# Opening of an eight-block transformer kernel: rope tables, grouping of the first transfers and place of the first weight heads changed

### What is the reference?

```python
c_act = jax.nn.silu(c)
for l in range(DEPTH):
    mod = c_act @ w_mod[l] + b_mod[l]                  # 6 x 1024 numbers
    sh_m, sc_m, g_m, sh_f, sc_f, g_f = jnp.split(mod, 6, axis=-1)
    h = rms_norm(x, mix_norm_pre[l]) * (1.0 + sc_m[:, None, :]) + sh_m[:, None, :]
    y = hybrid_mixer(h, positions, w_in[l], ...)       # begins with h @ w_in
    ...
# in hybrid_mixer
cq = rms_norm(cq, q_latent_norm)                       # cq: first 256 columns of h @ w_in
q = rope((cq @ w_q_up).reshape(...), positions)
q_idx = rope((cq @ w_qidx_up).reshape(...), positions)
# in rope
inv_freq = ROPE_THETA ** (-jnp.arange(0, d, 2, dtype=jnp.float32) / d)
ang = positions.astype(jnp.float32)[..., None] * inv_freq
cos = jnp.cos(ang)[:, :, None, :]
sin = jnp.sin(ang)[:, :, None, :]
```

### What was edited?

Two transfers (positions, and the columns of the constants from the frequencies on) are issued first, then c, then weight tiles 0 and 1, and then the modulation columns, in eight groups of two with a semaphore each; x and the matrix of ones go behind the second group, the per-layer columns `pa` behind the sixth, the other constants behind the last. VectorE makes the sine's arguments before the first group, the cosine's behind the second, and takes the reciprocal before the seventh. ScalarE makes the heads of tiles 0 and 1 right behind the silu, ahead of the squares, instead of behind them. The sum that gives the column `side` moves from the start to the end of VectorE's opening. In the mixer VectorE no longer makes the table arguments, and waits for the tables at tile 4 instead of tile 3.

```diff
@@ first_mixer @@
-    def first_mixer(sems, t0, h_ready, pa, rest_of=None, angles_in=None):
+    def first_mixer(sems, t0, h_ready, pa, rest_of=None, reduced=None):
...
@@ -1027,7 +1027,7 @@
                     act.activation(m.sq[:, c, :], bank[:], ACT.Square).then_inc(bank_free[t % 4], 1)
                     act.wait_ge(bank_free[t % 4], 1)
                     act.sem_inc(latent_sq, 1)
-                if t == 2 and angles_in is not None:
+                if t == 2 and reduced is not None:
                     act.wait_ge(reduced, 2)
                     act.activation(m.sin[:], m.sin[:], ACT.Sin, scale=side).then_inc(reduced, 1)
                     act.activation(m.cos[:], m.cos[:], ACT.Sin).then_inc(reduced, 1)
@@ -1176,22 +1176,13 @@
                 dve.tensor_tensor_reduce(raw_, raw_, m.sq[:].rearrange("p a t -> p (a t)"), 1.0, 0.0,
                                          ALU.mult, ALU.add, m.mod[:, at:at + 1]).then_inc(mod_used, 1)
 
-            if angles_in is not None:
-                table = Signal(dve, rope_order)
-                dve.wait_ge(angles_in, 16)
-                rope_angles(dve, table, posi1, ang1)
-                for quarter, dst in ((0.0, m.sin), (0.25, m.cos)):
-                    rope_turns(dve, table, ang1, turns1, quarter)
-                    rope_rest(dve, table, ang1, turns1, rest1)
-                    rope_clamp(dve, table, rest1, dst, quarter).then_inc(reduced, 1)
-
             freed = [1, 1, 1, 0, 1, 0, 0, 0]
             rounds = 0
             for t in range(OG0):
                 kind, c = kinds[t]
+                if t == 4 and reduced is not None:
+                    dve.wait_ge(reduced, 4)
                 if t == 3:
-                    if angles_in is not None:
-                        dve.wait_ge(reduced, 4)
                     dve.wait_ge(latent_root, 1)
                     dve.reciprocal(m.acc[:], m.acc[:]).then_inc(bank_free[4], 1)
                     dve.wait_ge(bank_free[4], 1)
@@ -1364,26 +1355,29 @@
         stage.late_turns, stage.early_ready, stage.late_ready = late_turns, early_ready, late_ready
         return stage
 
-    PRE_SEMS = ("x_in", "cst_in", "c_in", "c_act", "p_in", "pc_in", "pos_in", "eps_set", "side_set", "order") + tuple(
-        f"cols_in{j}" for j in range(4))
-    cols_per = MOD_FIRST // 4
+    PRE_SEMS = ("x_in", "ones_in", "cst_in", "reduced", "c_in", "c_act", "p_in", "pc_in", "pos_in", "eps_set", "side_set", "mods_set", "order") + tuple(
+        f"cols_in{j}" for j in range(MOD_FIRST // 2))
 
     def prelude(sems, jun):
 
-        x_in, cst_in, c_in, c_act, p_in, pc_in, pos_in, eps_set, side_set, order, *cols_in = sems
+        x_in, ones_in, cst_in, reduced, c_in, c_act, p_in, pc_in, pos_in, eps_set, side_set, mods_set, order, *cols_in = sems
 
         def sync(sp):
+            sp.dma_start(posi1[:], a["pos1"].partition_broadcast(P)).then_inc(pos_in, 16)
+            sp.dma_start(m.cst[:, C_FREQ:C_COLS], a["cst"][:, C_FREQ:C_COLS]).then_inc(pos_in, 16)
             sp.dma_start(cbc[:], a["c"].partition_broadcast(P)).then_inc(c_in, 16)
-            for j in range(4):
-                for c in range(cols_per * j, cols_per * (j + 1)):
+            s.loads(sp, 0, 2)
+            for j in range(MOD_FIRST // 2):
+                for c in (2 * j, 2 * j + 1):
                     sp.dma_start(first_mods[:, c, :], a["wmod"][c]).then_inc(cols_in[j], 16)
                 if j == 1:
                     sp.dma_start(m.x[:], a["x"]).then_inc(x_in, 16)
-                    sp.dma_start(m.cst[:], a["cst"]).then_inc(cst_in, 16)
-            for l in range(LAYERS):
-                sp.dma_start(m.pa[:, l, :], a["pcA"][l]).then_inc(p_in, 16)
-            s.loads(sp, 0, 2)
-            sp.dma_start(posi1[:], a["pos1"].partition_broadcast(P)).then_inc(pos_in, 16)
+                    sp.dma_start(m.cst[:, C_ONES:C_SEL], a["cst"][:, C_ONES:C_SEL]).then_inc(ones_in, 16)
+                if j == 5:
+                    for l in range(LAYERS):
+                        sp.dma_start(m.pa[:, l, :], a["pcA"][l]).then_inc(p_in, 16)
+            for part in (slice(0, C_ONES), slice(C_SEL, C_FREQ)):
+                sp.dma_start(m.cst[:, part], a["cst"][:, part]).then_inc(cst_in, 16)
             s.loads(sp, 2, RING)
             sp.dma_start(m.pc[:], a["pcB"][0]).then_inc(pc_in, 16)
 
@@ -1391,13 +1385,13 @@
             s.rests(pool, 0, 2)
 
         def tensor(pe):
-            pe.wait_ge(cst_in, 16)
+            pe.wait_ge(ones_in, 16)
 
         def scalar(act):
             act.wait_ge(c_in, 16)
             act.activation(cbc[:], cbc[:], ACT.Silu).then_inc(c_act, 1)
+            s.heads(act, 0, 2)
             act.wait_ge(eps_set, 2)
-            act.wait_ge(side_set, 1)
             act.activation(idle4, m.eps[:, 0:1].to_broadcast([P, 4]), ACT.Sqrt)
             act.wait_ge(x_in, 16)
 
@@ -1405,23 +1399,37 @@
             step, scaled = Signal(dve, jun.order), Signal(dve, jun.scaled_ready)
             dve.memset(m.eps[:, 0:1], EPS).then_inc(eps_set, 1)
             dve.memset(m.eps[:, 1:2], 0.0).then_inc(eps_set, 1)
-            dve.wait_ge(cst_in, 16)
-            dve.tensor_reduce(side, rot, AX_X, ALU.add).then_inc(side_set, 1)
+            table = Signal(dve, order)
+            dve.wait_ge(pos_in, 32)
+            rope_angles(dve, table, posi1, ang1)
+            def tables(quarter, dst):
+                rope_turns(dve, table, ang1, turns1, quarter)
+                rope_rest(dve, table, ang1, turns1, rest1)
+                rope_clamp(dve, table, rest1, dst, quarter).then_inc(reduced, 1)
+
+            tables(0.0, m.sin)
             dve.wait_ge(c_act, 1)
-            for j in range(4):
-                if j == 3:
+            for j in range(MOD_FIRST // 2):
+                if j == 2:
+                    tables(0.25, m.cos)
+                if j == 6:
                     jun.invert(dve, step)
-                dve.wait_ge(cols_in[j], 16 * cols_per)
-                for c in range(cols_per * j, cols_per * (j + 1)):
+                dve.wait_ge(cols_in[j], 32)
+                for c in (2 * j, 2 * j + 1):
                     dve.tensor_tensor_reduce(first_mods[:, c, :], first_mods[:, c, :], cbc[:], 1.0, 0.0,
-                                             ALU.mult, ALU.add, m.mod[:, c:c + 1]).then_inc(order, 1)
-            dve.wait_ge(order, MOD_FIRST)
+                                             ALU.mult, ALU.add, m.mod[:, c:c + 1]).then_inc(mods_set, 1)
+            dve.wait_ge(mods_set, MOD_FIRST)
             dve.wait_ge(p_in, 32)
             step(dve.tensor_tensor(m.mod[:, 0:MOD_FIRST], m.mod[:, 0:MOD_FIRST],
                                    m.pa[:, 0, A_BMOD:A_BMOD + MOD_FIRST], ALU.add))
             step(dve.scalar_tensor_tensor(S_MIX, mod(0, 1), 1.0, m.pa[:, 0, A_PRE:A_PRE + KD], ALU.add, ALU.mult))
             jun.split(dve, step, scaled)
-        return Stage(sync, gpsimd, tensor, scalar, vector)
+            dve.wait_ge(cst_in, 32)
+            dve.tensor_reduce(side, rot, AX_X, ALU.add).then_inc(side_set, 1)
+
+        stage = Stage(sync, gpsimd, tensor, scalar, vector)
+        stage.cst_in, stage.side_set, stage.reduced = cst_in, side_set, reduced
+        return stage
 
     mz = Arena(nc, mix0, MIX)
     q2 = mz("q2", [P, 4, T])
@@ -2159,10 +2167,10 @@
         names = (under("pre_", PRE_SEMS) + under("jun_", J_SEMS) + under("mix_", M1_SEMS) + under("out_", OUT_SEMS)
                  + ["gain_ready"])
         with phase(nc, *names) as (block, S):
-            jun = junction(take(S, "jun_", J_SEMS), pre=(S_MIX, mod(0, 0)), start_heads=0)
+            jun = junction(take(S, "jun_", J_SEMS), pre=(S_MIX, mod(0, 0)))
             pre = prelude(take(S, "pre_", PRE_SEMS), jun)
             mix = first_mixer(take(S, "mix_", M1_SEMS), 0, jun.h_ready, m.pa[:, 0, :], rest_of=0,
-                              angles_in=S["pre_pos_in"])
+                              reduced=pre.reduced)
             gain_ready = S["gain_ready"]
             prod = product_out(take(S, "out_", OUT_SEMS), IN1, 1, KD, m.hh, m.hl, G_MIX, (gain_ready, 1), True,
                                banks=(2, 3), late=(mix.early_ready, mix.late_turns, mix.late_ready))
@@ -2184,6 +2192,7 @@
             def _(pe):
                 pre.tensor(pe)
                 jun.tensor(pe)
+                pe.wait_ge(pre.cst_in, 32)
                 mix.tensor(pe)
                 prod.tensor(pe)
 
@@ -2191,6 +2200,7 @@
             def _(act):
                 pre.scalar(act)
                 jun.scalar(act)
+                act.wait_ge(pre.side_set, 1)
                 mix.scalar(act)
                 prod.scalar(act)
```

More of the change, by code:

```diff
@@ L693, in build @@
         "latent_sq", "latent_sum", "latent_root", "latent_ready", "sine_ready", "swapped_in0", "swapped_in1", "swapped_in2", "rope_done",
-        "conv_base", "conv_done", "ones_set", "reduced", "rope_order", "order", "act_order",
+        "conv_base", "conv_done", "ones_set", "order", "act_order",
```

(4 more changed lines are left out.)

### What does the profiler show before the change?

One profiled execution on the slowest core, in us unless ns is written; L12 is line 12 of the kernel. 1 busy time (PEld: TensorE's weight loads), 2 busy tenths in 40 slices (PEclk: granted clock), 3 DMA queues, 4 the chain that ended last, 5 costly groups with the idle time before them and its releaser, 6 DMA issues. The chain is left out here.

```text
span 3363.3 us, 39411 instructions
## 1 busy us (share of the span) xinstructions
PE 3132.9 (93%) x14764; PEld 2468.3 (73%) x14764; DVE 1576.9 (47%) x2533; ACT 1273.5 (38%) x2494; POOL 1306.3 (39%) x1118
## 2 busy tenths in 40 slices
PE   4986989998999989999999998999989999989998
PEld 3665768886766768886877785888868777768886
DVE  6786456621686344211343644554043445355521
ACT  3333532223434432233354433444234534334432
POOL 2332235543332224443442442444434334424443
PEclk9997989999999889999999998999999999989999
DMA  5324126632311113222321121223223211212321
GB/s 205 116 101 150 38 96 243 243 118 83 116 63 51 38 60 101 94 93 83 109 96 39 51 71 61 94 95 100 92 83 101 76 45 51 89 62 95 100 93 71
DMA packets 92397, 316.50 MB, mean 94 GB/s; under 512 B 11952, under 2 KB 12208, under 8 KB 92080
## 3 DMA queue, kind: packets, MB, share of 16 engines
q1 hardware_dynamic: 92208, 313.99, 28.3%
HBM read 301.36 MB, written 2.10 MB: 90 GB/s over the span
## 5 line engine op out<-in xcount | busy, mean ns | idle before, releaser
L184 POOL TENSOR_TENSOR wl<-raw,wh 128x512 fp32r<-128x512 f32 (+1 forms) x952 | 1242.5, 1309 | 1911.8 <-ACT wh L173 1909.5
L173 ACT ACTIVATE wh<-raw 128x512 fp32r<-128x512 f32 (+1 forms) x952 | 587.2, 623 | 1455.1 <-PE bank L203 1356.9
L201 PE MATMUL bank<-hh,wh 128*128 128x512 f32 x2496 | 1006.0, 403 | 65.4 <-DVE hl L458 60.0
L203 PE MATMUL bank<-hh,wl 128*128 128x512 f32 x2496 | 983.8, 394 | 0.0
L202 PE MATMUL bank<-hl,wh 128*128 128x512 f32 x2496 | 983.6, 394 | 0.0
L201 PEld LDWEIGHTS bank<-hh,wh 128*128 128x128 f32 x2496 | 476.2, 191 | 197.8 <-DVE hl L458 66.7
L203 PEld LDWEIGHTS bank<-hh,wl 128*128 128x128 f32 x2496 | 475.2, 190 | 102.4
L202 PEld LDWEIGHTS bank<-hl,wh 128*128 128x128 f32 x2496 | 476.4, 191 | 95.8 <-issue 0.5
L203 PE MATMUL bank<-hidh,wl 128*128 128x512 f32 x704 | 281.1, 399 | 0.0
L202 PE MATMUL bank<-hidl,wh 128*128 128x512 f32 x704 | 277.6, 394 | 0.0
L201 PE MATMUL bank<-hidh,wh 128*128 128x512 f32 x704 | 276.1, 392 | 0.0
(11 more groups left out here) (363 smaller groups left out, 3889.9 us busy)
## 6 DMA issues: line engine op xcount, KB each, us to landing
raw<-in_w SPq DMA_DIRECT2D x444, 512.0 KB, 3.4
mod_raw2a<-in_wmod SPq DMA_DIRECT2D x40, 512.0 KB, 4.6
mod_raw2b<-in_wmod SPq DMA_DIRECT2D x28, 512.0 KB, 4.5
raw<-in_w SPq DMA_DIRECT2D x32, 384.0 KB, 3.0
first_mods<-in_wmod SPq DMA_DIRECT2D x16, 512.0 KB, 13.5
rmod<-in_wmod SPq DMA_DIRECT2D x12, 512.0 KB, 4.1
tmp<-rawb SPq DMA_DIRECT2D x72, 64.0 KB, 2.2
turn<-sine SPq DMA_DIRECT2D x56, 64.0 KB, 2.0
```

The source lines that it names most:

```text
L173: act.activation(self.m.wh[:, t % 2, w_], self.m.raw[:, t % RING, w_], ACT.Copy)\
L184: pool.tensor_tensor(self.m.wl[:, t % 2, w_], self.m.raw[:, t % RING, w_], self.m.wh[:, t % 2, w_].bitcast(F32), ALU.subtract)\
L201: pe.matmul(out, wh, xh, start=start, stop=False)
L203: return pe.matmul(out, wl, xh, start=False, stop=stop)
```

### What were the times without the change?

| what | value |
|---|---|
| time, median of 3 | 3364.57 us |
| profiled execution: its time / its span | 3365.19 us / 3363.3 us |
| busy: TensorE, VectorE, ScalarE, GpSimd | 93%, 47%, 38%, 39% of the span |
| VectorE, first 12 modulation columns | start 22.47 us, reciprocal behind them starts 36.21 us |
| VectorE, last 4 modulation columns | start 39.60 us, last one read at 45.36 us |
| VectorE, table arguments (sine, cosine) | 58.55 to 74.30 us; the cosine pass alone 68.75 to 74.30 us |
| ScalarE, last head ahead of the tables' sine | 67.13 to 67.76 us |
| TensorE, 80 to 90 us | busy 0.07 us, granted clock 0.68 |
| TensorE, 90 to 97 us | 23 matmuls, granted clock 0.72; from 97 to 104 us 33 matmuls at 1.00 |
| GpSimd, the rests of tiles 0 and 1 | 35.61 to 42.06 us |

### Faster or slower?

The edit hardly moved the run time (-0.28%).

The changed kernel takes 3358.55 us, the median of 20 runs (3351.75 to 3363.09), against 3366.28 us for the kernel before, the median of 20 (3362.59 to 3372.4). The ratio of the two is 0.9972, 95% interval [0.9966, 0.9979]: 7.1 to 11.4 us less. The profiled execution took 3353.42 us with a span of 3351.7 us; that is 11.6 us less than the span of before, and so more than the medians differ. The last experiment bears on that.

The account below looks back on a forecast made before the run. The prediction took the opening to be bound by VectorE, not by transfers. Opening 6.2, latent chain 6.6 and clock 1.2 sum to 14.0 us off 3364.6, giving 3350.6 us, range 3346 to 3358.

Parts of the forecast that it names:

- The latent chain: Ahead of the first latent tile: ScalarE's 6.61 us wait goes, TensorE's idle 10.19 us falls to 3.6, gaining 6.6 us.
- The opening: Kernel start: VectorE's columns end at about 39.2 us, so TensorE starts 6.2 us earlier.
- The step's own terms: VectorE's opening: 12 columns done by about 31.5 us, then a 3.35 us reciprocal and four columns of 1.15 us.
- The clock: Behind TensorE's pause ahead of the latent tile: the shorter pause spares part of the stretch at clock 0.72, 1.2 us.
- the lead to be kept to the end: After the opening: TensorE is busy throughout from 100 to 150 us, so the lead is kept.
- The way to a slower kernel: Opening transfers: at 240 GB/s the last column lands at 52.5 us, VectorE ends at 54.8, giving 3374 us; chance slower 0.02.

Follow-up runs that it names:

- The last experiment: The changed kernel without an edit, run again beside the kernel before on one chip: 3354.56 us over 5 runs against 3366.75 over 15, ratio 0.9962 [0.9948, 0.9975].

### Why was the prediction right, and where its sizes were off?

The time forecast was 3350.6 us from 3364.6, that is 14.0 us off, with a range of 3346 to 3358. Measured on one set of runs the kernel went from 3366.28 to 3358.55 us, ratio 0.9972 [0.9966, 0.9979], 7.1 to 11.4 us off; the two profiled executions lie 11.6 us apart. The median itself lies 0.55 us above the range, in a set of runs where the kernel before was 1.7 us slower than in the three that the forecast starts from; 0.9972 of 3364.6 is 3355.2. The direction and the mechanism held; the sum was too large in two of its terms, and one thing that lies behind the change was left out.

**The main cause is VectorE's order of work.** Before, it stood idle until 22.3 us, waiting for a constant table, and made the arguments of the rope tables later, where ScalarE and TensorE waited for them. The change fills that idle time. The gain has two halves. I call "lead" how much earlier a matmul starts than the same matmul of the kernel before. With the table arguments alone moved to the front of the kernel before, the lead was 5.8 us at 336 us; with the tables alone put back in the changed kernel it was still 5.7 us. 5.8 + 5.7 = 11.5, against 11.85 us for the whole change at that place and 11.64 at the last matmul. The second half is not the idle time alone: with only VectorE's wait for the constants moved, the first dense matmul started 1.4 us earlier, of 4.6 us for the whole change. The rest of it comes with the order and grouping of the transfers and the early heads; of these only the heads were run apart.

**The latent chain (forecast 6.6 us, measured 6.4).** This step said that ScalarE's wait of 6.61 us for the cosine's arguments would go and take as much off TensorE's pause. TensorE's pause went from 10.19 to 3.90 us. In the two variants without the table change it stayed at 10.3 and 10.6 us. This term was right.

**The opening (forecast 6.2 us, measured 4.6).** This step laid VectorE's work end to end between the landings of the columns, each operation with the duration it has when GpSimd does nothing, and had the last column done at 39.2 us. It was done at 40.3 us. The step's own terms (31.5 + 3.35 + four times 1.15) add up to 39.45 us, so 0.25 us of the difference is its arithmetic. It missed that the weight heads, moved early, also move GpSimd's four subtractions under VectorE's sine pass and first column. Four VectorE operations grew there by 3.9 us together. Most of that filled time in which VectorE would have waited for columns: the twelfth column landed at 29.4 us in the changed kernel, so that even with no stretch the reciprocal could not have started before about 31.7 us (an estimate: the landing plus two columns of 1.15 us), and it started at 32.3. The stretch thus cost about 0.55 us net, later landings than assumed 0.2, the hand-over behind the reciprocal 0.1. Work added to this is paid in full: with GpSimd's four subtractions made twice, eight VectorE operations were stretched and the first dense matmul started 4.25 us later, at 47.9 us. The Trainium skill, SBUF — State Buffer, section "SBUF: two separate sides", states that VectorE and GpSimd share a port pair as a lock held for a whole instruction, for VectorE operations that have two SBUF inputs or run in a two-port mode. The traces agree, with one stretched operation of VectorE for each of GpSimd's (four for four, eight for eight), and with a reciprocal (one input) that took 3.35 us under GpSimd's work and without it. The other 0.5 us is a pause of VectorE at 42.3 us, ahead of the rest of h's first chunk, that the kernel before does not have; it shows in every run with both the tables and the eight groups early, in none of the others, and the trace names no cause.

The early heads are nevertheless right where they are. With them put back behind the squares, VectorE's saved time went into waits for columns (2.9 us, the longest 1.3 and 1.0), and a late column was stretched by 1.1 us; the first dense matmul started 0.85 us later, and at 336 us the lead was 2.3 us smaller. The medians do not show it (ratio 0.9961 [0.9946, 0.9976]).

**The clock (forecast 1.2 us, measured 0.3 and -0.7).** This step expected TensorE to spend less time at 1.2 GHz behind the shorter pause. The lead grew from 11.04 to 11.30 us there in one execution of the changed kernel. The pause of 3.9 us was still followed by matmuls at the low level until about 82.3 us, 3.4 us after the first latent matmul, against 4.0 us in the kernel before: the lower clock had lasted into useful work nearly as long in both. In a second execution of the changed kernel, with the same pause, it lasted 5.5 us, and the lead fell from 11.20 to 10.51 us. The forecast took its 1.2 us without a sum behind it, and no run shows a gain of that size.

**What was left out: the clock of the rest of the kernel.** The prediction took the lead to be kept to the end, and in the two profiles it is (11.85 us at 336 us, 11.64 at the end). But some executions lose 3 to 9 us later, at 1.2 GHz in the attention stages, near 350 or 1100 us: one execution of the changed kernel had a granted clock of 0.53 from 340 to 380 us, against 0.87 in another, and its lead fell from 11.85 us at 336 us to 2.96 at 575 us. Read as two groups, the lower groups of times of the two kernels differ by 12.4 and 11.7 us in two measurements, and the medians by less in one of them (7.7 us), as more of the changed kernel's executions fell in its upper group there. It was the other way round in the second (12.2 us), so nothing ties this to the change. The Trainium skill, TensorE: Matmul & The Clock Gate, section "What's actually happening", says that the number of matmuls at the low clock at the start of a kernel varies from run to run of the same kernel. The traces agree at the first dense tiles: two executions of the changed kernel stayed at the low level for 4.5 and 2.8 us behind their first dense matmul. They show the same far into the kernel, with leads of 11.64 and 2.93 us at the end.

The way to a slower kernel, transfers at 240 GB/s because of what travels ahead (1.4 MB are put ahead of the columns, not 1.6), did not come: they ran at about 400 GB/s from 6 to 37 us in both kernels, and the last column landed at 34.9 us against 34.4 forecast.

### What carries over to other kernels?

When an engine stands idle at the start for a transfer, look further down its own program for work that needs only small inputs and that others wait for; here 256 KB of positions and 64.5 KB of constants sent first turned 16 us of late work into 10 us of work in an idle time, worth about 6 us net of the 0.8 to 1.1 us that it cost the opening. Lay out the work of VectorE and GpSimd on one time axis when either moves: about 1 us per overlapping operation of this size came on top, and only where VectorE had no slack did it count: of the first 3.9 us of stretches about 0.55 us, of four more stretches all 4.2 us. When a gain is a few thousandths, compare the starts of paired instructions stretch by stretch before believing a median, since the clock of a far stage can move it by more.

### What did the runs show of the hardware that was not expected?

- GpSimd's subtraction of 128x512 elements stretched one VectorE operation by 0.94 to 1.06 us, whatever its own length (0.43, 0.69 or 1.22 us; eight of eight where the subtractions were made twice), and left a reciprocal of 3.35 us as it was. Where the two overlapped only in part, ahead of or behind a reciprocal, the stretch was 0.1 or 0.6 us. The VectorE work of the tables, 15.8 us beside GpSimd, took 9.8 us alone.
- The stretch goes both ways: the same subtraction of GpSimd took 1.26 us where it lay wholly under VectorE's reciprocal (kernel before), 1.44 to 1.71 us in the changed kernel beside the table arguments, and 2.24 us between the row products of 1024 columns when the subtractions were made twice.
- Two executions of the changed kernel agreed within 1.5 us matmul by matmul up to 340 us, and within 0.2 us at 336 us, and then parted by 9 us within 40 us, at a granted clock of 0.53 where the other had 0.87.
